# Late weight split in the tails, and a third weight tile beside the first two on the first blocks of a new input

## The diff under test

In the tail of `ffn_seven` ScalarE's copy of the next weight tile moves ahead of the wait for VectorE's addition and of the Square. VectorE's last `ahead()` (the low half of the second weight tile of the next stage) leaves its place in front of the last residual and is made in `root`, between the head term and the variance (`late_split`), at the two joints into the mixer and at that from F3 of layer 0 into F2 of layer 1. On TensorE `three_tiles` takes the place of `two_tiles` at the six joints into a feed-forward: in each block the highs of tiles 0 and 1, the low of tile 0 and the highs of tile 2, and behind the eight blocks the lows of tile 1 and then of tile 2. To have the third tile's low half in time, VectorE makes its second half after the fourth block's multiplication (`between`) instead of behind the eighth.

```diff
--- before.py
+++ after.py
@@ -1001,10 +1001,10 @@
                         ahead()
                 nc.scalar.activation(warm[:, :], ident[:, 0:1], ACT.Sqrt)
                 for m in range(KT - 1):
-                    act.wait_ge(evac_done, pos.count(RING + 1))
-                    nc.scalar.activation(acc[:, :] if m == 0 else tb[:, m % 2, :], xT[:, m, :], ACT.Square).then_inc(tail_squared, 1)
                     pos.step()
                     ahead()
+                    act.wait_ge(evac_done, pos.count(RING))
+                    nc.scalar.activation(acc[:, :] if m == 0 else tb[:, m % 2, :], xT[:, m, :], ACT.Square).then_inc(tail_squared, 1)
                 residual(True, KT - 1, N, next_l, None)
 
             act.wait_ge(consts_in, 32)
@@ -1419,6 +1419,27 @@
                 pos.step()
                 pos.step()
 
+            def three_tiles(K, rhs, before):
+
+                for a in range(2):
+                    slot_ready(a)
+                pe.wait_ge(evac_done, pos.free(2))
+                slots = [pos.slot(a) for a in range(3)]
+                for kt in range(K):
+                    before(kt, False)
+                    highs(rhs, kt, kt, slots[0])
+                    highs(rhs, kt, kt, slots[1])
+                    before(kt, True)
+                    lows(K, rhs, kt, kt, slots[0])
+                    if kt == K // 2:
+                        slot_ready(2)
+                    highs(rhs, kt, kt, slots[2])
+                for a in (1, 2):
+                    for kt in range(K):
+                        lows(K, rhs, kt, kt, slots[a])
+                for _ in range(3):
+                    pos.step()
+
             def token_sums(src, dst, blocks=range(4)):
 
                 for b in blocks:
@@ -1467,8 +1488,8 @@
             def ffn(F, l):
                 for n, (f0, nf) in enumerate(PARTS):
                     if n == 0:
-                        two_tiles(KT, h_split, h_wait(F.norm, l))
-                    tiles(2 * nf - (2 if n == 0 else 0), KT, h_split)
+                        three_tiles(KT, h_split, h_wait(F.norm, l))
+                    tiles(2 * nf - (3 if n == 0 else 0), KT, h_split)
 
                     def a_wait(kt):
                         if kt == 0 or kt == nf - 1:
@@ -1508,8 +1529,8 @@
                     nf, at = SEVEN_PARTS[n][1], a_place(n)
                     tile(nf, ((lambda kt: a_hi[:, at + kt, :]), (lambda kt: a_lo[:, at + kt, :])))
 
-                two_tiles(KT, h_split, h_wait(F.norm, l))
-                for _ in range(2 * PLAIN - 2):
+                three_tiles(KT, h_split, h_wait(F.norm, l))
+                for _ in range(2 * PLAIN - 3):
                     tile(KT, h_split)
                 a_waited = -1
                 for q, (n, f, tiles) in enumerate(seven_frames()):
@@ -2098,11 +2119,13 @@
                 v.tensor_scalar(var, (psM if stat is None else stat)[:, 0:4], 1.0 / width, EPS, ALU.mult, ALU.add)\
                     .then_inc(N.var_ready, 1)
 
-            def root(N, l):
+            def root(N, l, late_split=False):
 
                 var, dev, inv, aux = smalls(N.set)
                 dve.wait_ge(N.head_stat, N.turns(l) + 1)
                 chain.link(v.tensor_scalar(aux, psM[:, 0:4], 1.0 / D, EPS, ALU.mult, ALU.add))
+                if late_split:
+                    lo_of(1, D)
                 dve.wait_ge(N.stat_ready, N.turns(l) + 1)
                 v.scalar_tensor_tensor(var, psS[:, 1, T:T + 4], 1.0 / D, aux, ALU.mult, ALU.add).then_inc(N.var_ready, 1)
                 dve.wait_ge(N.std_ready, N.turns(l) + 1)
@@ -2110,7 +2133,7 @@
                 newton(var, inv, aux, lambda inv, aux: v.scalar_tensor_tensor(inv, aux, 1.5, inv, ALU.add, ALU.mult)
                        .then_inc(N.rstd_ready, 1))
 
-            def scaled(N, l, src, g, dst, sh=None, bc=None, kept=None):
+            def scaled(N, l, src, g, dst, sh=None, bc=None, kept=None, between=None):
 
                 into = kept or (lambda m: tb[:, m % 2, :])
                 dve.wait_ge(N.bc_ready, N.turns(l) + 1)
@@ -2131,17 +2154,20 @@
                                            ALU.mult, ALU.mult).then_inc(N.t_ready, 1)
                     if m >= 1:
                         rest(m - 1)
+                    if m == 3 and between:
+                        between()
                 rest(N.kt - 1)
 
             def split_done(N, l):
 
                 dve.wait_ge(N.h_ready, N.turns(l) * N.kt + N.kt)
 
-            def norm(N, l, g, sh=None, kept=None):
-                root(N, l)
+            def norm(N, l, g, sh=None, kept=None, three=False, late_split=False):
+                root(N, l, late_split)
                 lo_half(0)
-                scaled(N, l, lambda m: xT[:, m, :], g, h_split, sh, kept=kept)
-                lo_half(1)
+                scaled(N, l, lambda m: xT[:, m, :], g, h_split, sh, kept=kept, between=(lambda: lo_half(1)) if three else None)
+                if not three:
+                    lo_half(1)
 
             def residual(m, N=None, gate_col=None):
 
@@ -2436,7 +2462,7 @@
                     if m < KT - 2:
                         ahead()
                 square_added(KT - 2)
-                ahead()
+                assert shapes[at[0] + RING] == nxt[1]
                 v.memset(spare[:, 6:7], 0.0).then_inc(y_used, sum(len(tiles) for _, _, tiles in frames) + KT - 1)
                 residual(KT - 1, N, gate_col)
 
...
-            norm(N_ffn0, 0, lambda m: pc("ffn_norm", m))
+            norm(N_ffn0, 0, lambda m: pc("ffn_norm", m), three=True)
...
-            norm(N_ffn1, 0, lambda m: pc("ffn_norm", KT + m))
+            norm(N_ffn1, 0, lambda m: pc("ffn_norm", KT + m), three=True)
...
-                norm(N_f1, l, lambda m: gs[:, l, 0, m:m + 1], lambda m: shift[:, l, 0, m:m + 1], normed_at)
+                norm(N_f1, l, lambda m: gs[:, l, 0, m:m + 1], lambda m: shift[:, l, 0, m:m + 1], normed_at, True, l == 1)
...
-                norm(N_mix, l, lambda m: gs[:, l, 1, m:m + 1], lambda m: shift[:, l, 1, m:m + 1])
+                norm(N_mix, l, lambda m: gs[:, l, 1, m:m + 1], lambda m: shift[:, l, 1, m:m + 1], late_split=True)
...
-                norm(N_f2, l, lambda m: gs[:, l, 2, m:m + 1], lambda m: shift[:, l, 2, m:m + 1], normed_at)
+                norm(N_f2, l, lambda m: gs[:, l, 2, m:m + 1], lambda m: shift[:, l, 2, m:m + 1], normed_at, True)
```

## The computation

```python
def rms_norm_2(x, g):
    xf = x.astype(jnp.float32)
    y = xf * lax.rsqrt(jnp.mean(xf * xf, axis=-1, keepdims=True) + EPS)
    return (y * g.astype(jnp.float32)).astype(x.dtype)
...
        h = modulate(rms_norm_2(x, ffn1_norm[l]), mod[0], mod[1])
        x = x + FFN_RESIDUAL * (1 + mod[2])[:, None, :] * swiglu_2(h, ffn1_w_gu[l], ffn1_w_down[l])
        h = modulate(rms_norm_2(x, mix_norm[l]), mod[3], mod[4])
```

## The kernel as it stood

| what | value |
|---|---|
| median of three runs | 3484.94 us (3483.8 to 3488.14) |
| profiled execution | 3482.44 us |
| its span | 3480.7 us |
| TensorE busy | 3446.8 us, 99% of the span |
| TensorE weight loads | 2913.1 us, 84% |
| VectorE busy | 2438.7 us, 70% |
| ScalarE busy | 1525.4 us, 44% |
| mean granted TensorE clock | 0.996 |

### One profiled run, no edit

How to read it: one execution, slowest core, us unless ns; L and a number is a source line. 1 busy time by engine, 2 the same in 40 slices (tenths; PEclk the granted TensorE clock), 3 DMA queues, 4 the chain that set the end, 5 groups by cost and what they waited for, 6 DMA issues and landing times.

```text
span 3480.7 us, 51411 instructions
## 1 busy us (share of the span) xinstructions
PE 3446.8 (99%) x19752; PEld 2913.1 (84%) x19752; DVE 2438.7 (70%) x4219; ACT 1525.4 (44%) x2637; POOL 188.7 (5%) x266
## 2 busy tenths in 40 slices
PE   9999999999999999999999999999999999999999
PEld 7777777888876788888999788899989997878998
DVE  6777776666876567678667667766676667677666
ACT  5555554322343332224445444544454444444444
POOL 0000000000000000000100000010001100000100
PEclk9999999999999999999999999999999999999999
DMA  4222213656521265654555222465446543225553
GB/s 148 83 70 77 80 65 103 204 196 212 184 71 55 78 205 193 214 200 121 152 145 140 82 74 76 131 153 143 125 131 152 146 122 90 66 69 155 152 144 108
DMA packets 207829, 444.91 MB, mean 128 GB/s; under 512 B 28976, under 2 KB 78512, under 8 KB 207600
## 3 DMA queue, kind: packets, MB, share of 16 engines
q1 hardware_dynamic: 171952, 325.55, 29.6%
q0 software_dynamic: 35648, 116.28, 13.4%
HBM read 438.73 MB, written 2.10 MB: 127 GB/s over the span
## 4 chain that ended last, share of the span: by engine, by line
PE 93%; DVE 4%; issue 2%; ACT 2%; DMA 0%; SPq 0%; DVEq 0%; ACTq 0%
PE psP L1371 18%; PE psP L1376 18%; PE psP L1372 18%; PE psS L1502 7%; PE psS L1503 7%; PE psS L1501 7%; PE psP L1583 3%; PE psP L1590 3%; PE psP L1584 3%; PE psS L1929 1%; PE psM L1952 1%; PE psS L1646 1%; PE psS L1812 1%; PE psS L1615 1%; ACT w_hi L812 0%
## 5 line engine op out<-in xcount | busy, mean ns | idle before, releaser
L1371 PE MATMUL psP<-h_hi,w_hi 128*128 128x512 f32 x1512 | 604.2, 400 | 4.9 <-ACT h_hi L869 1.8
L1372 PE MATMUL psP<-h_hi,w_lo 128*128 128x512 f32 x1512 | 589.8, 390 | 0.0
L1376 PE MATMUL psP<-h_lo,w_hi 128*128 128x512 f32 x1512 | 580.1, 391 | 0.0
L1371 PE MATMUL psP<-a_hi,w_hi 128*128 128x512 f32 x1248 | 488.9, 392 | 1.1 <-ACT a_hi L1324 1.1
L1372 PE MATMUL psP<-a_hi,w_lo 128*128 128x512 f32 x1248 | 486.8, 390 | 0.0
L1376 PE MATMUL psP<-a_lo,w_hi 128*128 128x512 f32 x1248 | 485.6, 392 | 0.0
L2045 DVE TENSOR_TENSOR w_lo<-raw,w_hi 128x1024 fp32r<-128x1024 f32 (+3 forms) x408 | 382.9, 938 | 129.4 <-ACT w_hi L812 126.5
L812 ACT ACTIVATE w_hi<-raw 128x1024 fp32r<-128x1024 f32 (+3 forms) x408 | 338.9, 831 | 232.8 <-PE psP L1376 232.8
L818 ACT ACTIVATE ybuf<-psP 128x512 f32<-128x512 f32 x257 | 152.8, 595 | 593.2 <-PE psP L1376 591.9
L2339 DVE TENSOR_TENSOR s_lo<-s_raw,s_hi 128x1024 fp32r<-128x1024 f32 (+1 forms) x288 | 314.5, 1092 | 104.9 <-ACT s_hi L931 104.9
L1371 PEld LDWEIGHTS psP<-h_hi,w_hi 128*128 128x128 f32 x1512 | 284.3, 188 | 82.2 <-issue 26.0
(11 more groups left out here) (384 smaller groups left out, 6262.4 us busy)
## 6 DMA issues: line engine op xcount, KB each, us to landing
s_raw<-in_gu SPq DMA_DIRECT2D x360, 256.0 KB, 3.3
adaw<-in_ada POOLq DMA_DIRECT2D x96, 768.0 KB, 5.7
raw<-in_gu SPq DMA_DIRECT2D x120, 512.0 KB, 3.6
s_raw<-in_gu POOLq DMA_DIRECT2D x144, 256.0 KB, 3.9
raw<-in_down SPq DMA_DIRECT2D x128, 256.0 KB, 2.8
raw<-in_qkv SPq DMA_DIRECT2D x40, 512.0 KB, 3.5
raw<-in_mix_in SPq DMA_DIRECT2D x34, 512.0 KB, 3.6
raw<-in_qkv SPq DMA_DIRECT2D x64, 256.0 KB, 3.0
```

The lines of the kernel that those rows point to most:

```text
L1371: nc.tensor.matmul(psP[:, s, :], hi, rhs[0](kt), start=(n == 0), stop=False)
L1372: nc.tensor.matmul(psP[:, s, :], lo, rhs[0](kt), start=False, stop=False)
L1376: mm = nc.tensor.matmul(psP[:, s, :], w_hi[:, s, kt * P:kt * P + P], rhs[1](kt), start=False, stop=(n == K - 1))
```

## On the chip

Change in run time: -0.16%.

The changed kernel takes **3478.30 us** (median of 13 runs, 3476.07 to 3480.10) beside 3483.96 for the kernel before on the same chip (13 runs, 3480.86 to 3488.90): 5.66 us less, a ratio of 0.9984 with a 95% interval of 0.9977 to 0.9992. That is 0.16%, so by the 0.2% bound it is no change. The forecast was 3476.8, with "faster" as the likelier side. The time lies inside the range, about half way between the forecast and rival A (3479.7). By the gain, which is what the sum gives, 5.66 us lies near rival A (5.2) and well under the forecast (8.15): the time looks nearer to the forecast because the kernel before took 3483.96 here, 1.0 us less than the median from which the forecast was counted. The profiled execution has a span of 3475.6, 5.1 under the span before.

What follows compares the result with a forecast made beforehand. TensorE was taken as the bound, with 93% of the chain of waits. Tails 7.7, plus first blocks 1.4, minus 0.95 for the late fourth tile, make 8.15 us off the median 3484.94: 3476.8 us, range 3473.0 to 3481.5.

Steps and rivals of the forecast that it cites:

- rival A: At the joints: the clock falls go on; gain 5.2 us, so 3479.7 us, no change; chance 0.22.
- The late residual: Three long tails: residual starts 0.43 us after the last matmul, not 2.15; the moved w_lo delays the variance by 0.13.
- The clock in the tails: Three long joints: 27.41 us before, 18.93 after; gain 8.48, less 0.8 for half a fall each, taken as 7.7.
- the lower bound of the prediction: Three long joints: gain of 4.8 us if the clock goes on falling as it does now.
- Rival B: At the joints: TensorE's activity holds the clock and none falls; gain 8.95 us, so 3476.0 us; chance 0.15.
- Blocks at F2 and F3: First blocks there: three tiles cover TensorE's waits for h_lo, gaining 0.34 + 3 x 0.37 = 1.4 us.
- C: Fourth tile late at all six joints, the table load behind its wait at F2 and F3 too; 3478.7 us; chance 0.08.
- D: Three-tile blocks: rotating over three PSUM banks breaks the run of matmuls; 34.6 us lost, 3511 us; chance 0.04.
- Blocks at F0 and F1: First blocks there: a table load makes the fourth tile late by 0.4 us plus 0.08 restart; 0.95 us lost altogether.

Runs made afterwards that it cites:

- experiment 2: Three more small matmuls in each norm, into unread PSUM where TensorE had nothing to do, against the changed kernel: 3473.31 us, ratio 0.9971 to the kernel before.

## Afterwards

### Why the prediction came out as it did

- **The late residual.** Right, in place and size: 0.43, the split in the gap, 0.12 of delay for 0.13 forecast (variance at 2.70 for 2.58; the joint 6.31 forecast, 6.28 measured without a fall).
- **The clock in the tails: the step that failed.** The sum took 27.41 us for the long joints from rows in which each held a fall, and put the same joints at 18.93 plus half a fall each. It so booked 2.9 us of vanished falls as gain. The price of a fall, 0.53, was read from one joint; against the filled columns of the table, the falls of the three long joints cost 1.27, 0.46 and 1.98 before. Without falls the long joints are 3 x 7.90, and the late residual is worth 4.86 us: the lower bound of the prediction (4.8), not 7.7. The falls did not vanish; the changed kernel pays as much for them as the one before (5.0 and 5.2), partly in joints that had none. Rival A (falls go on, 5.2 in all, 0.22) was the right reading of the sum, and the forecast should have stood there.
- **Rival B.** It did not come: the clock fell in five of the ten joints. The Trainium skill (TensorE: Matmul & The Clock Gate, Part 1) has activity release the clock. Rival B took TensorE's waits for gone with the late residual; waits of 0.17 to 0.30 us were left, and thin work between them. The filled kernel, with no fall at any of the ten joints, is in keeping with the rule, but does not show which of the two the clock answers to. The Trainium skill, on the same page (A second HAM failure mode: psum-queue depth-cycling), tells of a kernel in which micro-idle between groups of matmuls makes the clock swing. This case agrees in so far as short waits between groups are all that stands ahead of a fall (0.17 us in the joint of 7.04 us); the cycling through PSUM banks that the page ties it to was not tested here.
- **Blocks at F2 and F3.** Forecast 1.4, measured 0.32 each, 1.3, without falls (1.0 by the medians); the h_lo waits fell from 4.6 to 1.7 us in the span. No fourth tile was late there (its first matmul follows at 0.23 us at all four), so C is refuted. D is refuted by the 16.40 us for 72 matmuls, 0.2278 each.
- **Blocks at F0 and F1.** The cause is right, the size a little low: 1.12 for 0.95. The fourth tile's first two matmuls start 0.65 and 0.33 us after the one before, where the pitch is 0.23. The load cost its 1.28 us: 614.18 + 1.28 = 615.46, and the next activation starts at 615.48; moving the load took the same 1.28 off the chain (4.60 to 3.32). The Trainium skill (ScalarE: Activation LUTs, What ACT_TABLE_LOAD costs) adds a drain of about as much; here none shows, and the measurement decides.
- **In sum.** Of the forecast 8.15 us 5.0 are the change's own: tails 2.8 too high, blocks 0.3. The measured 5.66 lies 0.6 above that, less than the width of its interval (5 us). The likelier side, faster by over 0.2%, missed. That the time still came within 1.5 us of the forecast is in part luck: 1.0 of it is the kernel before, which was faster than the median from which the forecast was counted.

### What to carry to other kernels

Before a long joint is priced by its length, split it into waiting and clock: take the length at the full clock, and book a fall as a separate term that stays until something fills the stretch. Two versions whose clocks fall at different joints can't be compared to a few microseconds; fill TensorE's waits in both, all of them, and compare then, which here narrowed the spread of the runs from 4 to 8 us to 0.9 to 3.0 in the five kernels without falls and made the account add up. The fill is worth as much as the change: 30 small matmuls into unread PSUM gave the changed kernel 5.0 us. On the kernel before the same 30 gave nothing, as the long joints kept their falls; 39 gave 5.2. A table load that a new order puts behind a wait can be had earlier by one activation on a column.

### What the runs showed of the hardware

The clock fell in joints where TensorE waited at most 0.30 us at a time ahead of the fall, and at different joints in different kernels with identical code there: 6.11 and 6.84 us for the joint into F2 of layer 0. In one execution of the late split alone, three long joints have the same wait of 0.47 us, and two of them take 6.95 us while one falls and takes 8.12. So whether a joint falls is not a property of its code alone; what the code sets is whether it can. With the waits of all ten joints filled, none of them fell in the profiled executions of five kernels; with a wait of 0.47 us or more left in the long joints, six of nine fell (three kernels with the fill of experiment 2); with the four spare matmuls taken out, all nine joints into a further stage fell, and cost up to 2.5 us in the dense work behind. What decides among the joints of one execution stays open, and so does whether the waits or the thin work bring the falls.
